# State-space branch of a decoder layer: recurrence over 64 chunk states of four positions instead of a scan over 256 positions

**Profile.** How to read it: one execution, slowest core, us unless ns; L and a number is a source line. 1 busy time by engine, 2 the same in 40 slices (tenths; PEclk the granted TensorE clock), 3 DMA queues, 4 the chain that set the end, 5 groups by cost and what they waited for, 6 DMA issues and landing times.

```text
span 683.3 us, 9293 instructions
## 1 busy us (share of the span) xinstructions
PE 601.9 (88%) x3095; PEld 493.1 (72%) x3095; DVE 576.3 (84%) x832; ACT 409.0 (60%) x629; POOL 147.7 (22%) x146
## 2 busy tenths in 40 slices
PE   2993875957799999999689999999999999999787
PEld 2872643634599989987578887788878887788665
DVE  4899999999997775576848998999899998999852
ACT  6451560622287776255347777877787778777641
POOL 6459697797401110000100000000000000000000
PEclk9997787989799999999689999999999999999999
DMA  9982131113044434655109999999999999999201
GB/s 228 342 304 63 61 123 62 62 63 122 15 156 135 129 124 151 230 188 172 61 1 305 354 369 356 329 339 347 380 336 325 354 370 353 302 349 376 109 1 61
DMA packets 56338, 145.34 MB, mean 213 GB/s; under 512 B 11089, under 2 KB 11442, under 8 KB 56306
## 3 DMA queue, kind: packets, MB, share of 16 engines
q1 hardware_dynamic: 55962, 144.75, 61.5%
q0 software_dynamic: 288, 0.17, 0.3%
q10 hardware_dynamic: 56, 0.01, 0.0%
HBM read 143.87 MB, written 1.05 MB: 212 GB/s over the span
## 4 chain that ended last, share of the span: by engine, by line
PE 59%; DVE 9%; issue 4%; ACT 3%; ACTq 0%; DVEq 0%
PE pj L1343 14%; PE pj L1345 14%; PE pj L1344 13%; PE sc L1343 4%; PE sc L1345 4%; PE sc L1344 4%; DVE wlo L833 2%; PE pj L1639 1%; PE tp L1685 1%; ACT whi L579 1%; DVE tt L872 1%; PE pj L1662 1%; PE pj L1663 1%; DVE xnl L872 1%; PE tp L1525 1%
## 5 line engine op out<-in xcount | busy, mean ns | idle before, releaser
L833 DVE TENSOR_TENSOR wlo<-raw,whi 128x2048 fp32r<-128x2048 f32 x133 | 309.0, 2334 | 32.9 <-ACT whi L579 32.1
L579 ACT ACTIVATE whi<-raw 128x2048 fp32r<-128x2048 f32 x134 | 256.2, 1916 | 45.5 <-PE pj L1345 28.8
L1343 PE MATMUL pj<-whi,hgh 128*128 128x512 f32 x256 | 104.1, 407 | 0.0
L1345 PE MATMUL pj<-whi,hgl 128*128 128x512 f32 x256 | 101.8, 397 | 0.0
L1344 PE MATMUL pj<-wlo,hgh 128*128 128x512 f32 x256 | 101.6, 397 | 0.0
L489 POOL TENSOR_SCALAR nrm<-nrm 128x16 f32<-128x16 f32 (+1 forms) x7 | 2.5, 359 | 400.8 <-ACT yl L588 395.7
L1343 PE MATMUL pj<-whi,ah 128*128 128x512 f32 x160 | 67.9, 424 | 3.6 <-DVE wlo L833 2.1
L1344 PE MATMUL pj<-wlo,ah 128*128 128x512 f32 x160 | 65.2, 407 | 0.0
L1345 PE MATMUL pj<-whi,al 128*128 128x512 f32 x160 | 65.0, 406 | 0.0
L1345 PEld LDWEIGHTS pj<-whi,hgl 128*128 128x128 f32 x256 | 48.6, 190 | 11.5
L1343 PEld LDWEIGHTS pj<-whi,hgh 128*128 128x128 f32 x256 | 48.9, 191 | 10.5 <-DVE hgl L872 0.5
(11 more groups left out here) (314 smaller groups left out, 1178.3 us busy)
## 6 DMA issues: line engine op xcount, KB each, us to landing
raw<-in_w_exp_gate_dram SPq DMA_DIRECT2D x64, 512.0 KB, 4.7
raw<-in_w_exp_up_dram SPq DMA_DIRECT2D x64, 512.0 KB, 6.2
raw<-in_w_exp_down_dram SPq DMA_DIRECT2D x64, 512.0 KB, 5.6
raw<-in_w_in_dram SPq DMA_DIRECT2D x44, 512.0 KB, 4.8
raw<-in_w_attn_up_dram SPq DMA_DIRECT2D x8, 512.0 KB, 4.7
raw<-in_w_out_dram SPq DMA_DIRECT2D x8, 512.0 KB, 4.5
raw<-in_w_ple_gate_dram SPq DMA_DIRECT2D x8, 512.0 KB, 5.8
raw<-in_w_ssm_up_dram SPq DMA_DIRECT2D x4, 512.0 KB, 4.4
```

The lines of the kernel that those rows point to most:

```text
L579: e.activation(whi[:, i % NSPL, :], raw[:, i % NRAW, :], ACT.Copy).then_inc(hi_done, 1)
L833: w.tensor_tensor(wlo[:, i % NRAW, :], raw[:, i % NRAW, :], whi[:, i % NSPL, :].bitcast(F32), ALU.subtract).then_inc(lo_done, 1)
L1343: m.matmul(o, lh, rh, start=start, stop=False, skip_group_check=True)
L1345: return m.matmul(o, ll, rh, start=False, stop=stop, skip_group_check=True)
```

**Starting point.**

| | value |
|---|---|
| measured, median of 3 runs | 685.13 us (684.49 to 685.44) |
| the profiled execution's own time | 685.01 us |
| span of the profiled execution | 683.3 us |
| PE (TensorE matmul) busy | 601.9 us (88%) |
| PEld (weight load) busy | 493.1 us (72%) |
| DVE (VectorE) busy | 576.3 us (84%) |
| ACT (ScalarE) busy | 409.0 us (60%) |
| POOL (GpSimd) busy | 147.7 us (22%) |

**Reference program.**

```python
def s5_ssm(u, lam_re, lam_im, log_step, b_re, b_im, c_re, c_im, d_skip):
    ...
    uf = u.astype(f32).reshape(bsz, s, SSM_GROUPS, SSM_GROUP)   # 256 positions, 32 groups x 16 channels
    dt = jnp.exp(log_step.astype(f32))[:, None]
    mag = jnp.exp(lr * dt)
    ab_re = mag * jnp.cos(li * dt)
    ab_im = mag * jnp.sin(li * dt)
    ...
    bu_re = jnp.einsum('bsgh,gph->bsgp', uf, bb_re)             # 64 complex states per group
    bu_im = jnp.einsum('bsgh,gph->bsgp', uf, bb_im)
    a_re = jnp.broadcast_to(ab_re, bu_re.shape)
    a_im = jnp.broadcast_to(ab_im, bu_im.shape)
    _, _, st_re, st_im = lax.associative_scan(_complex_linear_combine, (a_re, a_im, bu_re, bu_im), axis=1)
    y = (jnp.einsum('bsgp,ghp->bsgh', st_re, c_re.astype(f32))
         - jnp.einsum('bsgp,ghp->bsgh', st_im, c_im.astype(f32))
         + d_skip.astype(f32) * uf)
```

**Patch.** Four positions make a chunk. The recurrence runs over 64 chunk states, in passes of four tiles (k = 0 to 3) on VectorE, which now also rotates back. What a chunk puts into its state is one product with B weighted by powers of the decay (`weighted_b`, `chunk_inputs`); what positions of one chunk give each other is a block-triangular matrix (`chunk_kernels`, copied to `tm` by ScalarE); what the former chunks give is a product with C weighted by powers (`weighted_c`, `cz`). u and the result are rearranged between positions and chunks by 16 small DMAs and 32. GpSimd no longer takes part in tables, rotations and the low part of piece 1. Removed bodies that the section above prints are cut to their first line.

```diff
-LO_BY_POOL = (1,)
...
-TILES_AT = {6 + j: (j, j + 1) for j in range(0, ST, 2)}
-YT_AT = {9 + j: j for j in range(ST)}
 HALF_PIECES = 2 * (P_G - P_QKV)
+CH = 4
+NCH = S // CH
+NQ = ST // 4
+BT_AT = {7: 0, 13: 1, 17: 2, 21: 3}
+BU_AT = {9: 0, 15: 1, 19: 2, 23: 3}
+Y_AT = {13: 0, 17: 1, 21: 2}
...
+                if n == 9:
+
+                    sp.wait_ge(pj_read[G_U % 2], read_count(G_U))
+                    for i in range(CH):
+                        for jj in range(4):
+                            sp.dma_start(u4[32 * i:32 * i + 32, :, jj, :], uT[32 * jj:32 * jj + 32, :, i, :])\
+                                .then_inc(u4_in, 16)
+                if n in (19, 23):
+
+                    q = (n - 19) // 4
+                    sp.wait_ge(ysb_done, q + 1)
+                    for i in range(CH):
+                        for jj in range(4):
+                            sp.dma_start(y[32 * jj:32 * jj + 32, 2 * q:2 * q + 2, NCH * i:NCH * i + NCH],
+                                         ysb[q][32 * i:32 * i + 32, :, jj, :]).then_inc(y_in, 16)
...
-            def split_lo(i):
-
-                pool.wait_ge(hi_done, i + 1)
-                g.tensor_tensor(wlo[:, i % NRAW, :], raw[:, i % NRAW, :], whi[:, i % NSPL, :].bitcast(F32),
-                                ALU.subtract).then_inc(lo_pool, 1)
...
-            def rotate_back(j):
...
+            def decay_rows(k):
+
+                if k == 0:
+                    act.wait_ge(mag_done, 1)
+                else:
+                    act.wait_ge(rot_done, k)
+                e.activation(magt[:, :, 1:], ss[:, 8, 4 * k:4 * k + 4].unsqueeze(2).to_broadcast([P, 4, NCH - 1]),
+                             ACT.Copy).then_inc(magt_done, 1)
+
+            def ex_expand(k):
+
+                act.wait_ge(wb_done, k + 1)
+                if k:
+                    act.wait_ge(k_pe, k)
+                for gl in range(2):
+                    ins = e.activation(ex[:].rearrange("p r j (i h) -> p (r j i) h", h=32)[:, :, SH * gl:SH * gl + SH],
+                                       eq.rearrange("p r j i h -> p (r j i) h"), ACT.Copy, scale=mk[:, gl:gl + 1])
+                ins.then_inc(ex_done, 1)
+
+            def bt_evac(k):
+
+                act.wait_ge(b_pe, k + 1)
+                e.activation(bt[:].rearrange("p r j n -> p (r j n)"), sc[:].rearrange("p r n -> p (r n)"), ACT.Copy)\
+                    .then_inc(bt_done, 1)
+
+            def cz_expand(k):
+
+                act.wait_ge(wc_done, k + 1)
+                for r in range(2):
+                    for gl in range(2):
+                        m_ = mk[:, 2 * r + gl:2 * r + gl + 1]
+                        h = slice(SH * gl, SH * gl + SH)
+                        e.activation(cz[:, r, :, 0, h], cc[:, r, 4 * k:4 * k + 4, :], ACT.Copy, scale=m_)
+                        ins = e.activation(cz[:, r, :, 1:, h], cg[:, r].rearrange("p n j h -> p j n h"), ACT.Copy,
+                                           scale=m_)
+                ins.then_inc(cz_done, 1)
+
+            def t_evac(k):
+
+                act.wait_ge(k_pe, k + 1)
+                if k == 0:
+                    act.wait_ge(tm_zero, 1)
+                bank = sc[:, 0, :].rearrange("p (j n) -> p j n", j=4)
+                for i in range(CH):
+                    rows = slice(32 * i, 32 * i + 32)
+                    ins = e.activation(tm[rows, :, 32 * i:], bank[rows, :, 32 * i:], ACT.Copy)
+                ins.then_inc(t_done, 1)
+
+            def ysb_evac(q):
+
+                act.wait_ge(y_pe, 2 * q + 2)
+                e.activation(ysb[q], ov[:].rearrange("p (k j m) -> p k j m", k=2, j=4), ACT.Copy).then_inc(ysb_done, 1)
...
+                    c_evac()
+                if n == P_QKV + 2:
+                    decay_rows(0)
+                if n in (5, 8, 10, 12):
+                    ex_expand((5, 8, 10, 12).index(n))
+                if n in (6, 9, 11, 13):
+                    k = (6, 9, 11, 13).index(n)
+                    bt_evac(k)
+                    cz_expand(k)
+                if n in (8, 11, 13):
+                    decay_rows((8, 11, 13).index(n) + 1)
+                if n in (7, 10, 12):
+                    t_evac((7, 10, 12).index(n))
+                if n == 11:
+                    ysb_evac(0)
...
+            split_lo(1)
...
+            tt_reader = []
+
+            def tt_free():
+
+                st.wait()
+                for done, count in tt_reader:
+                    dve.wait_ge(done, count)
+
+            def product(dst, xs, zs, done, k):
+
+                tt_free()
+                q = [tt[:, i // 2, 256 * (i % 2):256 * (i % 2) + 256].rearrange("p (a j h) -> p a j h", a=4, j=4)
+                     for i in range(4)]
+                x = [v_.unsqueeze(3).to_broadcast([P, 4, 4, SH]) for v_ in xs]
+                z = [v_.unsqueeze(1).to_broadcast([P, 4, 4, SH]) for v_ in zs]
+                st.add(tt_(q[0], x[0], z[0], ALU.mult))
+                st.add(tt_(q[1], x[1], z[1], ALU.mult))
+                st.add(tt_(q[2], x[0], z[1], ALU.mult))
+                st.do(tt_(q[3], x[1], z[0], ALU.mult))
+                st.add(tt_(dst[0], q[0], q[1], ALU.subtract))
+                tt_(dst[1], q[2], q[3], ALU.add).then_inc(done, 1)
+                tt_reader[:] = [(done, k + 1)]
+
+            def weighted_b(k):
+
+                if k == 0:
+                    dve.wait_ge(bc_in, 64)
+                else:
+                    dve.wait_ge(ex_done, k)
+                j = slice(4 * k, 4 * k + 4)
+                product([eq[:, r].rearrange("p j i h -> p i j h") for r in range(2)], [ss[:, 4 * r:4 * r + 4, j] for r in range(2)], [bst[:, r, j] for r in range(2)], wb_done, k)
+
+            def weighted_c(k):
+
+                if k == 0:
+                    dve.wait_ge(cc_done, 1)
+                else:
+                    dve.wait_ge(cz_done, k)
+                j = slice(4 * k, 4 * k + 4)
+                product([cg[:, r] for r in range(2)], [ss[:, 16 + 4 * r:20 + 4 * r, j] for r in range(2)], [cc[:, r, j] for r in range(2)],
+                        wc_done, k)
+            weighted_b(0)
+            split_lo(4)
             dve.wait_ge(lam_pe, 1)
             w.tensor_copy(lam[:], sc[:, 1, 0:1]).then_inc(lam_done, 1)
-            def scan_pair(tiles, y_chunk):
...
+            weighted_c(0)
+            split_lo(5)
+
+            def table(i):
+                L = 2 ** i
+                if i == 0:
+                    tt_free()
+                t1 = tt[:].rearrange("p a n -> p (a n)")[:, 0:2 * ST * L].rearrange("p (r j l) -> p r j l", r=2, j=ST)
+                c, s_ = (pw[:, r, i + 2, :].unsqueeze(2).to_broadcast([P, ST, L]) for r in range(2))
+                old, new = ptab[:, :, :, 0:L], ptab[:, :, :, L:2 * L]
+                for r in range(2):
+                    st.add(tt_(new[:, r], old[:, r], c, ALU.mult))
+                    ins = st.add(tt_(t1[:, r], old[:, 1 - r], s_, ALU.mult))
+                st.wait()
+                st.add(tt_(new[:, 0], new[:, 0], t1[:, 0], ALU.subtract))
+                st.do(tt_(new[:, 1], new[:, 1], t1[:, 1], ALU.add))
+            for i in range(5):
+                table(i)
+            split_lo(6)
+            table(5)
+            split_lo(7)
+
+            def rotate(k):
+
+                b = k % 2
+                r_, x, x2 = rs[:, b, :], tt[:, 0, :], tt[:, 1, :]
+
+                def parts(t_):
+                    return t_.rearrange("p (r n) -> p r n", r=2)
+                c, s_ = (ptab[:, i, 4 * k:4 * k + 4, :].rearrange("p j m -> p (j m)").unsqueeze(1)
+                         .to_broadcast([P, 2, 256]) for i in range(2))
+                decay = magt[:].rearrange("p j m -> p (j m)")
+                dve.wait_ge(bu_full, k + 1)
+                if k >= 2:
+                    dve.wait_ge(y_pe, k - 1)
+                dve.wait_ge(magt_done, k + 1)
+                tt_free()
+                st.add(tt_(parts(x), parts(sc[:, 1, :]), s_, ALU.mult))
+                tt_(parts(r_), parts(sc[:, 1, :]), c, ALU.mult).then_inc(bu_read, 1)
+                st.wait()
+                dve.wait_ge(bu_read, k + 1)
+                st.add(tt_(r_[:, 0:256], r_[:, 0:256], x[:, 256:512], ALU.add))
+                st.do(tt_(r_[:, 256:512], r_[:, 256:512], x[:, 0:256], ALU.subtract))
+                for n in range(2):
+                    z = r_[:, 256 * n:256 * n + 256]
+                    st.add(w.tensor_tensor_scan(z, decay, z, 0.0, ALU.mult, ALU.add))
+                st.wait()
+                st.add(tt_(parts(x), parts(r_), c, ALU.mult))
+                st.do(tt_(parts(x2), parts(r_), s_, ALU.mult))
+                st.add(tt_(r_[:, 0:256], x[:, 0:256], x2[:, 256:512], ALU.subtract))
+                tt_(r_[:, 256:512], x[:, 256:512], x2[:, 0:256], ALU.add).then_inc(rot_done, 1)
+                tt_reader[:] = [(rot_done, k + 1)]
+            rotate(0)
+            split_lo(8)
+            weighted_b(1)
+            weighted_c(1)
+            split_lo(9)
```

(175 more changed lines are left out.)

261 lines of the change are left out of this document (55 added, 206 removed).

**Forecast.** VectorE set the pace in pieces 2 to 13; with 64 us less on it, TensorE would bound the stage. 685 - 33 (stage ends earlier) + 2 (later gelu) = 654 us, between 638 and 671 us.

**Outcome.** Change in run time: -4.5%.

The changed kernel took 654.39 us (median of 4 runs, 653.99 to 654.95) against 685.03 us before (now the median of 4 runs): ratio 0.9552, 95% interval 0.9537 to 0.9568, so 30.6 us less. The forecast was 654.0 us. The total agrees to 0.4 us, but two steps of the sum were wrong by 17 to 18 us each, in opposite directions.

What follows compares the result with a forecast made beforehand.

Steps and rivals of the forecast that it cites:

- two steps of the sum: Sum 685 - 33 + 2: q, k, v stage ending some 33 us earlier, later gelu giving back about 2 us.
- VectorE sets the pace, and would have 64 us less in the stage: Pieces 2 to 13, 33 to 185 us: VectorE busy 28.9 to 29.8 of every 30 us, 64 us shorter after.
- four rotation passes: New branch on VectorE: 23 us in four rotation passes, estimated from such sizes at the quiet rate.
- slowness beside a busy GpSimd: Old branch on VectorE: 128x256 additions take 989 ns against 416 elsewhere, low parts 2702 against 2292 in quiet stretches.
- the stage of q, k and v ends 33 us earlier: Pieces 2 to 13: from 33 us on, TensorE's work and waits give about 150 us; stage ends some 33 us earlier.
- 35 to 45 of branch matmuls: TensorE in pieces 2 to 13: the branch's own matmuls become 35 to 45 us in 250 small ones.
- ten of waits: TensorE in pieces 2 to 13: ten or so us of waits on the chain through VectorE, ScalarE and rearranging DMAs.
- The forecast's 30 us for the old branch: TensorE in pieces 2 to 13: the old branch's own matmuls were 30 us.
- TensorE would bound the stage: Pieces 2 to 13: the stage becomes bound by TensorE and ends some 33 us earlier.
- the later gelu behind a DMA gives back 2 us: Gelu, placed two heads later behind a DMA, gives back about 2 us.
- The strongest way to a slower kernel: Four new passes: fixed engine order makes each wait an unhidden round trip, about 18 us each, near 692 us; slower 0.04.

**Why the total was right and two of its steps were wrong.**

**The main cause.** The kernel got faster because VectorE, which set the pace while the projections of q, k and v ran, had 65.7 us less to do over the execution (576.3 to 510.6 us busy). In that stage it was busy for 149.0 us before and for 75.7 after. The stage ended 50.9 us earlier, 134.1 instead of 185.0 us; the next stage gave 19.2 us back; the rest of the kernel kept its length within 1 us; the measured difference is 30.6 us.

**What the 50.9 us consist of.** Some 30 us are what GpSimd's rotation of the old states cost VectorE. With that rotation left out of the kernel before, and all of VectorE's instructions kept, the stage ended at 154.9 us: 128x256 additions took 414 ns instead of 989 and 858, and with the scans and the low parts the shorter instructions sum to 30.2 us. But GpSimd's rotations must be done somewhere: with all of them on VectorE and the old tiling, the kernel took 688.4 us, 0.5% more than before. The chunks make the difference: rotating back costs VectorE 8.2 us in four passes, where it cost 33 us in sixteen. The other 21 us of the stage stand in no run of their own; they go with the smaller number of scans, additions and tables and with the low part of piece 1, which VectorE makes in 2.3 us and GpSimd made in 4.5. The two parts are not independent: with 49 us of such products and sums put back on GpSimd beside the changed kernel, the stage ended 12.1 us later and the kernel took 665.6 us.

**Right: VectorE sets the pace, and would have 64 us less in the stage.** Measured over the execution 65.7; in the stage itself 73, since 7 us went into the next one with the fourth pass. The sizes taken from quiet instructions of the same shape held: 21.8 us in the four rotation passes (forecast 23), 17.4 us of weighted products (20), about 12 us of tables (10). The forecast also said that part of the old time was slowness beside a busy GpSimd; the run without its rotation shows it. It gave 989 ns for the old additions, which holds for half of them. The Trainium skill, SBUF — State Buffer, section Who interferes with whom, says that a VectorE instruction with two inputs in SBUF contends with a GpSimd instruction that reads SBUF, and that one with at most one such input (outside the 2-port modes) does not. The runs agree on both: without GpSimd's rotation the additions with both inputs in SBUF went from 989 to 414 ns, and the products with one input in PSUM stayed as they were, 674 and 679 ns.

**Wrong: the stage of q, k and v ends 33 us earlier.** It ended 50.9 us earlier. The forecast counted from 33 us 69 us of projections, 7 of transposes, 35 to 45 of branch matmuls and ten of waits; it named about 150 us as the end, though these terms make 154 to 164. Measured from 30.4 us on: 70 us in which projections ran, 5 us of transposes, 23 us for the branch and 5 us of waits, all of them for ScalarE. The term that was most in error is the branch, 23 us for a forecast of 35 to 45: another 6 us of it, most of the fourth pass, moved into the next stage, and its matmuls overlap, so that durations added up are not the time they take. The forecast's 30 us for the old branch were such a sum (19.2 and 11.2 us for two groups that run into each other); TensorE spent 26 us on it. The waits came to half of what was forecast. That TensorE would bound the stage was nearly right: it was busy 27 to 30 of every 30 us, but with most of ScalarE's expansions of C left out the stage ended 5.9 us earlier, so about 6 us belong to ScalarE's chain, the lower granted clock after a wait for it included (0.50 from 105 to 110 us, 1.00 in that run). Leaving out half of the in-chunk matmuls moved the end of the stage by 0.5 us only.

**Wrong: the later gelu behind a DMA gives back 2 us.** This is the step that failed most. The stage of gates and attention took 91.0 us instead of 71.8. TensorE waited 11.8 us in one place, because SyncE issued the 16 rearranging DMAs from 156 us on, one by one at 0.6 us, behind the load of piece 23, which had to wait for a free buffer until 155 us, while the data had been ready since 150. VectorE could not start the gelu's argument before 168 us, ScalarE waited for that with its gelu, and behind the gelu stood the copy of the attention weights that TensorE needed. With these DMAs behind the load of piece 22, half of them from GpSimd's queue, the kernel took 644.4 us and TensorE's wait fell from 12.8 to 3.6 us. The forecast's 2 us are about the time of one landing (1.8 us) and hold neither the issue nor the place in the queue. The place and the second queue were changed together, so their shares stay open. Of the remaining 9.7 us of the 19.2, the fourth pass on TensorE is 6.2 us, and the rest goes with the 3.6 us of wait that are left.

The Trainium skill, DMA: Bandwidth & Descriptors, section Issuing engines are not separate DMA queues, says that issuing from several engines saves only the time of issuing, which is usually small relative to the DMA. Here it was not small: for 16 KB transfers one issue took 0.6 us and sixteen on one queue 10.2 us, and the last landed 1.8 us after its issue.

**The two errors cancel.** The first was 18 us too cautious, the second 17 us too hopeful. That the forecast of 654.0 us met 654.4 is luck, and only the marks between the stages show it.

**The strongest way to a slower kernel** was that VectorE, ScalarE and TensorE wait for each other in every pass. The waits exist, VectorE waits 27.8 us for TensorE in the four passes, but they fall on the engine that has become free. What TensorE loses to the round trips is the 6 us of ScalarE's chain. The price that was set for this way does not come out either: four passes of 18 us are 72 us, and added to 654 they give 726 us, not 692.

**What to carry to other kernels.**

When work moves off the engine that sets the pace, sum up each stage to its own mark and look at what the next stage starts to wait for: here the gain of 50.9 us and the loss of 19.2 us stand in different stages. Do not add up the durations of small matmuls that overlap; take the time that they cover. Count a group of small DMAs by number times issue time, and by what stands ahead of them in their queue, not by landing time. And before an engine is given work "for free" beside VectorE, compare the time of VectorE's instructions of one shape beside it and in quiet.

**What the runs showed of the hardware.**

- Beside a GpSimd that is busy with products and sums in SBUF, VectorE's additions of 128x256 took 989 ns (a second group 858) instead of 414, the subtraction for the low part on average 2952 ns from 80 to 190 us instead of 2291, and second-half scans 711 instead of 462; products that read PSUM took 674 against 679. The scans of first halves, of the same size, took 397 to 400 ns with and without GpSimd's rotation; in the pair of tiles that was looked at (132.2 to 133.5 us) GpSimd stood idle while they ran. The means hide that single instructions are held up: the second-half scans had a median of 466 ns and a longest of 1480.
- Small matmuls with 32 output rows and 32 to 128 columns overlap: the 192 records of three passes have a mean of 240 ns, 46 us added up, but cover 5.8 us, and half of them left out was worth 2.6 us of cover.
- A DMA of 16 KB took 0.59 to 0.60 us to issue on SyncE's queue and 0.54 us on GpSimd's, and landed 1.7 to 1.8 us later on both (medians, with the two queues side by side). The 16 in a row on SyncE's queue landed 2.3 us after issue in the median.
